# Weight rows of 8 KB, laid 8448 B apart in memory instead of 8192 B

## The diff under test

The host appends 64 float32 of zeros to each of the 2048-element rows of `weights`, so that a row begins 8448 B after the one before it. A load takes the first 2048 elements of each row. The 64 added elements are never read, and the buffers in SBUF are laid out as before.

```diff
 RING = 14
+PITCH = SLOT + 64
@@
             def load(n):
                 if n >= RING:
                     sp.wait_ge(*freed(n))
-                sp.dma_start(ring[n % RING][:, :], weights[n]).then_inc(landed[n % RING], 16)
+                sp.dma_start(ring[n % RING][:, :], weights[n, :, 0:SLOT]).then_inc(landed[n % RING], 16)
@@
         _slots(a["w_peer_q"][0], 4 * NKEY, 4)])
+    weights = np.concatenate([weights, np.zeros((N_W, P, PITCH - SLOT), np.float32)], axis=2)
```

## The program it belongs to

```python
z = x @ w_in + b_in                        # 2048 x 8704: GLU | q | k | v | gate_a | gate_b
m = sigmoid(gate_a) * (silu(LN(conv31(glu))) @ w_conv_out) + sigmoid(gate_b) * attention(q, k, v)
x = LN1(alpha * x + m @ w_mix_out)
q = x @ w_peer_q                           # 8 heads, two halves of 128
best, eidx = top16 of (top16(q1 @ keys1) + top16(q2 @ keys2))   # 128 experts for each token
h = einsum('cd,ced->ce', x, expert_u[eidx])
y = einsum('ce,ced->cd', gelu(h) * softmax(best), expert_v[eidx])
x = LN2(alpha * x + y)
```

## Where the time went without the edit

| | |
|---|---|
| time, median of 3 runs | 728.18 us (727.62 to 728.35) |
| profiled execution: span of the slowest core (core 4) | 736.4 us |
| profiled execution: spans of all 8 cores | 721.0 to 736.4 us |
| PE (TensorE) busy | 552.4 us, 75% |
| DVE (VectorE) busy | 376.6 us, 51% |
| hardware queue (weights and inputs) | 16758 packets, 116.09 MB |
| software queue (gathered expert rows) | 18432 packets, 122.27 MB |
| in the chain that ended last: DMA of weights | 21% |

### Its profile

How to read it: one execution, slowest core, us unless ns; L and a number is a source line. 1 busy time by engine, 2 the same in 40 slices (tenths; PEclk the granted TensorE clock), 3 DMA queues, 4 the chain that set the end, 5 groups by cost and what they waited for, 6 DMA issues and landing times.

```text
span 736.4 us, 6515 instructions; the slowest of 8 cores (721.0 to 736.4 us)
## 1 busy us (share of the span) xinstructions
PE 552.4 (75%) x2508; PEld 232.1 (32%) x2508; DVE 376.6 (51%) x752; ACT 84.8 (12%) x267; POOL 205.6 (28%) x135
## 2 busy tenths in 40 slices
PE   3799999999977866587923036322497988999996
PEld 0122323344311212256613034121242544444331
DVE  0500497321100100229889999999989845681002
ACT  0000011642100010021010013200131012000000
POOL 0000000000000000004383547866688633243400
PEclk9799998888888899989865565555587588888887
DMA  8999999999999999999999999998999999988992
GB/s 241 335 345 341 340 341 336 346 343 336 341 339 344 343 335 341 341 340 343 335 336 342 339 340 319 337 346 295 332 312 331 343 342 329 314 279 274 307 345 102
DMA packets 35221, 238.78 MB, mean 324 GB/s; under 512 B 5510, under 2 KB 5766, under 8 KB 6314
## 3 DMA queue, kind: packets, MB, share of 16 engines
q0 software_dynamic: 18432, 122.27, 48.9%
q1 hardware_dynamic: 16758, 116.09, 46.5%
HBM read 249.78 MB, written 0.52 MB: 340 GB/s over the span
## 4 chain that ended last, share of the span: by engine, by line
PE 42%; DMA 27%; DVE 25%; issue 2%; POOL 1%; SPq 1%; ACT 0%; DVEq 0%
DMA ring<-weights 21%; PE sc L757 14%; DVE ring L1337 13%; PE z L418 12%; DMA ring<-exp_u,expert 4%; PE z L701 2%; DMA ring<-exp_v,expert_v 2%; PE z L468 2%; PE yps L713 2%; DVE hot_a L1216 2%; DVE claims L1222 2%; PE z L471 1%; PE tr L686 1%; POOL ring L384 1%; PE sc L672 1%
## 5 line engine op out<-in xcount | busy, mean ns | idle before, releaser
L384 POOL DMA_INDIRECT ring<-exp_u,expert x64 | 116.7, 1824 | 290.6 <-DVE expert L1205 211.2
L1337 DVE SCALAR_TENSOR_TENSOR ring<-ring,x 128x2048 f32<-128x2048 f32 x64 | 144.0, 2286 | 6.4 <-DMA ring<-exp_u,expert 6.2
L757 PE MATMUL sc<-ring,spread 128*64 128x512 f32 x512 | 142.5, 714 | 4.8 <-DMA ring<-exp_v,expert_v 4.8
L418 PE MATMUL z<-ring,xT 128*64 128x512 f32 x384 | 106.0, 696 | 6.8 <-DMA ring<-weights 6.8
L388 POOL DMA_INDIRECT ring<-exp_v,expert_v x64 | 87.4, 1365 | 82.3 <-PE sc L757 49.4
L757 PEld LDWEIGHTS sc<-ring,spread 128*64 128x64 f32 x512 | 39.9, 157 | 91.4 <-issue 82.5
L672 PE MATMUL sc<-claims,hot_a 128*128 128x128 f32 x128 | 22.6, 359 | 52.7 <-DVE claims L1222 52.7
L701 PE MATMUL z<-table,hot_at 128*128 128x256 f32 x128 | 45.1, 502 | 7.8 <-ACT z L908 7.8
L418 PEld LDWEIGHTS z<-ring,xT 128*64 128x64 f32 x384 | 29.4, 152 | 66.2 <-issue 49.1
L418 PE MATMUL z<-ring,mT 128*64 128x512 f32 x128 | 32.2, 624 | 16.3 <-DMA ring<-weights 15.5
L713 PE MATMUL yps<-posts,hot_a 128*128 128x64 f32 x128 | 23.2, 366 | 23.4 <-DVE posts L1309 23.4
(11 more groups left out here) (256 smaller groups left out, 562.3 us busy)
## 6 DMA issues: line engine op xcount, KB each, us to landing
ring<-weights SPq DMA_DIRECT2D x108, 1024.0 KB, 33.7
xT<-x_t SPq DMA_DIRECT2D x1, 1152.0 KB, 11.9
ring<-exp_u,expert POOLq DMA_INDIRECT x64, 17.8
ring<-exp_v,expert_v POOLq DMA_INDIRECT x64, 16.7
out<-y SPq DMA_DIRECT2D x2, 256.0 KB, 2.2
xT<-x_t SPq DMA_DIRECT2D x1, 384.0 KB, 3.6
par<-params SPq DMA_DIRECT2D x1, 272.0 KB, 14.1
con<-consts SPq DMA_DIRECT2D x1, 172.0 KB
```

The lines of the kernel that those rows point to most:

```text
L384: pool.indirect_dma_start(ring[n % RING][:, :], None, exp_u, bass.IndirectOffsetOnAxis(ap=expert[:, unit, k:k + 1], axis=0)).then_inc(gath ...
L418: m = pe.matmul(z[T * e:T * e + T, bank, 0:width], stationary(kt), w[:, c:c + width], start=not begun and kt == 0, stop=kt == n_kt - 1)
L757: m = pe.matmul(sc[T * e:T * e + T, b, :], spread[:, unit, k, :], w[:, c:c + B], start=False, stop=last)
L1337: dve.scalar_tensor_tensor(out=row, in0=row, scalar=1.0, in1=x2[:].rearrange("p c f -> p (c f)"), op0=ALU.mult, op1=ALU.mult, accum_out=hi ...
```

## Forecast, written ahead of the run

The prediction took the weight stream to bound the kernel up to about 330 us; 332 us times a rate change near zero gave 0 us, the rest untouched, hence 728.2 us, with a range of 722.5 to 736 us.

## On the chip

New time over old: 0.9976, so close to no change.

| | before | rows 8448 B apart |
|---|---|---|
| time, median of 20 runs each | 728.19 us | 726.9 us |
| ratio | | 0.9976, 95% interval 0.9966 to 0.9987 |
| spans of the 8 cores in the profiled execution | 721.0 to 736.4 us | 719.0 to 726.2 us |

The ratio is not the quotient of the two medians, which differ by 1.3 us. The 10 us between the two profiled spans are not the effect: the one of before comes from an execution above its kernel's median, in which the cores' mean clocks were 0.78 to 0.82, where they are 0.85 to 0.87 after.

The account below looks back on a forecast made before the run.

Parts of the forecast that it names:

- The bound: Up to about 330 us the weight stream limits the kernel: DMA share 1.00 at 341 GB/s, 108 slots making 332 us.
- the 27.4 us that were to cap the gain: TensorE's waits for weights in the weight-stream stage, 27.4 us, as the most that better rates could gain.
- The rate: Weight stream up to 330 us: 341 GB/s, with a change near zero; 1% of rate would give 3.3 us.
- 332 us times a rate change near zero gives 0 us: Sum for the weight-stream stage: 0 us of change, the rest of the kernel untouched, so 728.2 us.
- The order in which rows lie thus seems to matter little: From 330 us on, scattered 8 KB expert rows come at 338 GB/s, DMA share 0.99, so row order hardly counts.
- The way to slower: Weight stream: every second row touches 17 pieces of 512 B, not 16; at worst 10 us, 738 us; slower: chance 0.28.
- The chances: Whole kernel: 0.23 for faster by over 0.2%, 0.49 for within 0.2%, 0.28 for slower by over 0.2%.

## Review

### Why the prediction was wrong

**The main cause.** The kernel became faster by 0.24% because the 16 pieces in which each load of weights lands come closer together, at an unchanged rate. In the two traces the last piece of a load came 5.1 us after the mean of its pieces before the change and 3.0 us after it (slots 80 to 95, all cores); call that the lag. The first gather of expert rows, which needs 96 of the 108 slots, started at 330.3 us in place of 332.1 us. These two traces differ in TensorE's clock as well. A second chip gives the same without that: on four cores with clocks of 0.86 to 0.87 in both, the first gather started at 334.3 us in the changed kernel, and at 336.5 us with the rows and slots of before and only zeros behind the last slot. That the lag is what counts was shown by a layout that makes it large: with rows 8448 B apart but every 1 MB slot at a multiple of 2 MB, the lag rose to 16.6 us against 6.3 us with packed rows, and the kernel took 747.7 us in place of 735.7 us. The mean piece of slot 95 landed at 312.9 against 312.3 us there, but the last one at 331.7 against 318.7 us, and the first gather started at 348.5 in place of 337.1 us.

**The bound was right in the main.** The prediction said that the weight stream bounds the kernel up to 330 us. TensorE does not: when its clock went from 0.81 to 1.00 from 120 to 220 us, its waits for weights grew from 27.4 to 41.1 us on core 4, and the first gather came only 1.9 us earlier on average. So the 27.4 us that were to cap the gain were the slack at a low clock. But that all 108 slots at 341 GB/s make 332 us is near 330 us by coincidence. The first gather needs slots 0 to 95, the last of which was complete at 313.3 us, and comes 19 us later, when the experts are chosen.

**The rate was right.** It said that the rate would change by about nothing: 341 GB/s before, 340 to 341 GB/s after (core 4, 20 to 330 us).

**The step that failed** is "332 us times a rate change near zero gives 0 us". It took the end of the stage for bytes over rate. A slot is of use only when the slowest of its pieces is there, and the pieces are not kept together: a load lands 33 us after its issue, and before the change the lag grew from 2.2 us in slots 4 to 7 to 5.1 us in slots 80 to 95. The term that was missing is the change of the lag, -2.1 us in those slots. The first gather came 1.9 us earlier and the end 1.7 us. The Trainium skill ("DMA: Bandwidth & Descriptors", section "Why a DMA increments its semaphore by 16 and not by 1") says that a DMA is split over up to 16 engines, each of which adds 1 when its own data is there, and that "only the full 16 means 'all data landed'". This case's traces agree: 16 landing events for each load, up to several us apart.

**"The order in which rows lie thus seems to matter little"** rested on the gathers' 338 GB/s for scattered rows. The prediction added itself that those rows too begin at multiples of 8192 B. It is again a rate, and a rate doesn't show the lag. Over the layouts tried the order matters from -0.3% to +1.4%.

**The way to slower did not show.** It was that every second row, starting at 256 B past a multiple of 512 B, costs a piece more, 3.1% of the stream or 10 us, which would have given 738 us. With only the stream left, run four times over, rows 8448 B apart took 1361.1 us against 1365.5 us, not 41 us more; and rows 8704 B apart, all at multiples of 512 B, were no faster than 8448 B (735.4 and 734.3 us on one chip).

**The chances.** Half of them were on no difference, and 23% on a gain over 0.2%. The gain is just past that bound. The range of 722.5 to 736 us held the time, but the sum behind it would have given the same 0 us for the layout that took 12 us more than its twin.

**What stays open.** The change does two things: a row starts elsewhere within 8192 B, and a slot starts 32 KB further on within each megabyte than the one before. Gaps between slots with packed rows brought the lag to 3.3 us and the mean span from 731.8 to 730.6 us; both together brought the span to 730.0 us; the rows alone, on fixed multiples of 2 MB, made it 743.1 us. Packed rows there, which also read the same place of every slot, had 731.4 us, so it is not fixed slots as such that are slow. It fits that a piece of a load, if it reads the same place of every slot, can be slow each time and falls further behind, while drifting slots share that out. This was inferred from times and lags; which pieces lag, and what in the memory makes their places slow, was not measured. Nor is it known why rows 8448 B apart are so much worse than packed ones on fixed slots. A larger tensor as such does nothing that can be seen (1.0003, 0.9982 to 1.0025).

### What to carry to other kernels

- For a stage bound by a queue of transfers, look at when the last piece of each transfer lands beside the GB/s: two layouts whose bytes arrive at the same rate differed by 12 us in 736 here.
- Padding isn't good or bad in itself. Rows 8448 B apart gave -0.3% with slots that drift by 32 KB and +1.4% with slots at multiples of 2 MB. Of the padded rows only those whose slots also drift were faster; each such layout has to be timed.
- For effects of 0.2%, take the mean span of all cores and an inner milestone as well as the slowest core's time, and compare cores at like clocks.

### What the runs showed of the hardware

- The pieces of a load drift apart while the queue stays full: with nothing but loads, the last of 16 came 0.9 us after their mean in the first eight loads and 9.5 us in loads 324 to 417 (rows 8192 B apart), at 337 to 339 GB/s from 300 to 1200 us.
- How far they drift depends on where rows and slots start: 3.3 to 16.6 us in slots 80 to 95 over six layouts of the same bytes, in packets of the same 8 KB.
- TensorE's clock counts for little where the stream bounds the kernel: cores with a mean granted clock over 0.85 and cores at 0.81 to 0.84 differ by about 1 us in their spans (731.6 against 732.5 us in the kernel before).
- Two chips differed in the rate of the same stream: 340 to 341 GB/s on core 4 of the first, 334 to 338 on core 4 of the second, and 728.2 against 736.3 to 737.5 us for the same kernel.
